# Feed-forward segments of a hybrid decoder step: engine loops written out with constants

### What does this kernel compute?

```python
mod = jax.nn.silu(c) @ p['w_ada'] + p['b_ada']
sh1, sc1, g1, sh2, sc2, g2, sh3, sc3, g3 = jnp.split(mod, N_MOD, axis=-1)
h = modulate(rmsnorm(x, p['g_ffn1']), sh1, sc1)
x = x + 0.5 * g1[:, None, :] * swiglu(h, p['w_up1'], p['w_down1'])   # D_FF = 5632
h = modulate(rmsnorm(x, p['g_mix']), sh2, sc2)
o, new_state = hybrid_mixer(h, ...)
x = x + g2[:, None, :] * o
h = modulate(rmsnorm(x, p['g_ffn2']), sh3, sc3)
x = x + 0.5 * g3[:, None, :] * swiglu(h, p['w_up2'], p['w_down2'])
```

### What does the change do?

The loops on all four engines are gone; every round is emitted by the Python loop, so that step numbers, semaphore counts and addresses are constants. The order of the matmuls, conversions and DMAs of each engine stays. The tests that asked whether a step number is a constant are gone, as it now always is one.

```diff
-        def turns(eng, seg, peel_first=False, peel_last=False, chain=None, links=0):
-
-            n = seg[2]
-            lo, hi = int(peel_first), n - int(peel_last)
-            for i in range(min(lo, n)):
-                yield i, i == n - 1
-            if hi - lo == 1:
-                yield lo, lo == n - 1
-            elif hi > lo:
-
-                if chain is None:
-                    with eng.Fori(lo, hi) as i:
-                        yield i, False
-                else:
-                    with chain.loop(lo, hi, links) as i:
-                        yield i, False
-            for i in range(max(hi, lo), n):
-                yield i, True
+        def turns(seg):
+
+            for i in range(seg[2]):
+                yield i, i == seg[2] - 1
...
-                if isinstance(vec, int) and vec >= SHF:
+                if vec >= SHF:
                     src = w_ada_f[:, k, (vec - SHF) * D:(vec - SHF + 1) * D]
-                elif isinstance(vec, int):
+                else:
                     src = w_ada[:, k, vec * D:(vec + 1) * D]
-                else:
-                    src = w_ada[:, k, bass.ds(vec * D, D)]
...
-                for i, _ in turns(sp, seg, peel_first=s_first == 0 or dynamic_f, peel_last=dynamic_f):
+                for i, _ in turns(seg):
...
-                for i, last in turns(act, seg, peel_first=n == 0, peel_last=differs(n)):
+                for i, last in turns(seg):
...
-                links = per * (1 if kind == "up" else 3 if squares else 1)
-                for i, last in turns(dve, seg, peel_first=n == 0, peel_last=differs(n), chain=ch, links=links):
+                for i, last in turns(seg):
...
-                if before is not None and not (isinstance(before, int) and before == 0):
+                if before:
                     pe.wait_ge(drained[par], before)
...
-                for i, last in turns(pe, seg, peel_first=n == 0):
+                for i, last in turns(seg):
```

More of the change, by code:

```diff
@@ L17 @@
-from contextlib import ExitStack, contextmanager
+from contextlib import ExitStack
 import concourse.bass as bass
@@ L137, in link @@
         self.wait()
[L139 to L146, removed]
 def build(nc, ins, outs):
@@ L454, in ada_load @@
             def ada_load(a, vec, k):
-                if not isinstance(a, int) or a >= 4:
+                if a >= 4:
                     sp.wait_ge(ada_used, a - 3)
-                if isinstance(vec, int) and vec >= SHF:
+                if vec >= SHF:
                     src = w_ada_f[:, k, (vec - SHF) * D:(vec - SHF + 1) * D]
-                elif isinstance(vec, int):
+                else:
                     src = w_ada[:, k, vec * D:(vec + 1) * D]
-                else:
-                    src = w_ada[:, k, bass.ds(vec * D, D)]
                 sp.dma_start(ada[:, k % 4, :], src).then_inc(ada_landed[k % 4], 16)
@@ L470, in _ @@
                 kind, s_first, _, per, vec0, _, _, what = seg
-                dynamic_f = vec0 is not None and vec0 >= SHF
-                for i, _ in turns(sp, seg, peel_first=s_first == 0 or dynamic_f, peel_last=dynamic_f):
+                for i, _ in turns(seg):
                     for k in range(per):
@@ L475, in _ @@
                         for j in range(4):
-                            if not isinstance(s, int) or s >= 1:
+                            if s >= 1:
                                 sp.wait_ge(lo_done, s * 8 + (2 * j - 6))
@@ L600, in hi_piece @@
                 act.wait_ge(w_landed[m // 2], s * 16 + 16)
-                if not isinstance(v, int) or v >= 4:
+                if v >= 4:
                     act.wait_ge(piece_used, v - 3)
@@ L606, in pieces_ahead @@
                 for m in (2 * j + 3, 2 * j + 4):
-                    if m == 3 and isinstance(s, int) and s in NORM_STEPS:
+                    if m == 3 and s in NORM_STEPS:
                         continue
@@ L877, in pieces_ahead @@
                 for m in (2 * j + 3, 2 * j + 4):
-                    if m == 3 and isinstance(s, int) and s in NORM_STEPS:
+                    if m == 3 and s in NORM_STEPS:
                         continue
-                    if m == 10 and isinstance(s, int) and s + 1 in NORM_STEPS:
+                    if m == 10 and s + 1 in NORM_STEPS:
                         continue
@@ L1350, in ada_product @@
                 if k == 0:
-                    if isinstance(vec, int) and vec == 0:
+                    if vec == 0:
                         pe.wait_ge(c_ready, 1)
```

### What did one profiled run look like?

How to read it: one execution, slowest core, us unless ns; L and a number is a source line. 1 busy time by engine, 2 the same in 40 slices (tenths; PEclk the granted TensorE clock), 3 DMA queues, 4 the chain that set the end, 5 groups by cost and what they waited for, 6 DMA issues and landing times.

```text
span 2266.4 us, 40943 instructions
## 1 busy us (share of the span) xinstructions
PE 2142.8 (95%) x17101; PEld 1968.3 (87%) x17101; DVE 1173.7 (52%) x1582; ACT 848.9 (37%) x1031; POOL 126.5 (6%) x146
## 2 busy tenths in 40 slices
PE   5599999999999999989988999999999999999997
PEld 1189999988989998979988898899999988899996
DVE  1454444444434445567788877444545534345555
ACT  0143333333323333346655543333333433233333
POOL 0000000000000000001567000000000000000000
PEclk9799999999999999999999999999999999999998
DMA  9988865678878657757454456865546688775452
GB/s 388 403 303 307 311 229 198 242 273 295 313 278 301 238 195 265 266 168 220 155 171 147 154 181 225 297 231 178 176 148 183 225 327 310 259 265 173 151 182 89
DMA packets 380732, 533.65 MB, mean 235 GB/s; under 512 B 11815, under 2 KB 356783, under 8 KB 357807
## 3 DMA queue, kind: packets, MB, share of 16 engines
q1 hardware_dynamic: 358288, 519.28, 65.9%
q10 hardware_dynamic: 22303, 12.33, 1.9%
HBM read 524.37 MB, written 7.19 MB: 235 GB/s over the span
## 4 chain that ended last, share of the span: by engine, by line
PE 80%; DMA 8%; DVE 7%; ACT 2%; issue 1%; POOL 1%; SPq 1%; ACTq 0%; DVEq 0%; POOLq 0%
PE main L1392 25%; PE main L1393 24%; PE main L1394 24%; DMA ada<-in_w_ada 7%; PE b L1356 6%; DVE w_lo L873 2%; ACT w_hi L603 1%; DMA ada<-in_w_ada_f 1%; DVE ntile L929 1%; DVE h_lo L924 0%; SPq L464 0%; PE b L1341 0%; DVE rec L1187 0%; POOL state L566 0%; DVE rstd L917 0%
## 5 line engine op out<-in xcount | busy, mean ns | idle before, releaser
L873 DVE TENSOR_TENSOR w_lo<-raw,w_hi 128x1024 fp32r<-128x1024 f32 (+2 forms) x720 | 798.6, 1115 | 921.5 <-ACT w_hi L603 916.2
L603 ACT ACTIVATE w_hi<-raw 128x1024 fp32r<-128x1024 f32 (+2 forms) x720 | 685.9, 957 | 1089.8 <-PE main L1394 1082.1
L1392 PE MATMUL main<-h_hi,w_hi 128*128 128x264 f32 x3664 | 1056.2, 288 | 19.3 <-DVE h_lo L924 7.9
L1393 PE MATMUL main<-h_lo,w_hi 128*128 128x264 f32 x3664 | 1048.4, 286 | 0.0
L1394 PE MATMUL main<-h_hi,w_lo 128*128 128x264 f32 x3664 | 1046.4, 286 | 0.0
L1392 PEld LDWEIGHTS main<-h_hi,w_hi 128*128 128x128 f32 x3664 | 696.4, 190 | 47.8 <-issue 31.0
L1393 PEld LDWEIGHTS main<-h_lo,w_hi 128*128 128x128 f32 x3664 | 694.5, 190 | 0.5
L1394 PEld LDWEIGHTS main<-h_hi,w_lo 128*128 128x128 f32 x3664 | 694.3, 189 | 0.0
L1392 PE MATMUL main<-act_hi,w_hi 128*128 128x264 f32 x1408 | 402.2, 286 | 0.0
L1394 PE MATMUL main<-act_hi,w_lo 128*128 128x264 f32 x1408 | 400.4, 284 | 0.0
L1393 PE MATMUL main<-act_lo,w_hi 128*128 128x264 f32 x1408 | 399.9, 284 | 0.0
(11 more groups left out here) (213 smaller groups left out, 731.2 us busy)
## 6 DMA issues: line engine op xcount, KB each, us to landing
raw<-in_w_up SPq DMA_DIRECT2D x176, 1024.0 KB, 5.7
ada<-in_w_ada SPq DMA_DIRECT2D x144, 1024.0 KB, 9.2
raw<-in_w_down SPq DMA_DIRECT2D x96, 768.0 KB, 4.7
raw<-in_w_in SPq DMA_DIRECT2D x36, 1024.0 KB, 5.3
ada<-in_w_ada_f SPq DMA_DIRECT2D x32, 1024.0 KB, 10.8
raw<-in_w_down SPq DMA_DIRECT2D x32, 512.0 KB, 4.4
raw<-in_w_out SPq DMA_DIRECT2D x16, 1024.0 KB, 5.3
state<-in_state_ssm ACTq DMA_DIRECT2D x16, 256.0 KB, 3.2
```

The lines of the kernel that those rows point to most:

```text
L603: A(split_view(w_hi, m, kind), raw_piece(m, kind), ACT.Copy).then_inc(hi_done, 1)
L873: TT(split_view(w_lo, m, kind), raw_piece(m, kind), split_view(w_hi, m, kind).bitcast(F32), ALU.subtract).then_inc(lo_done, 1)
L1392: MM(out, wh, hi[:, k, :], start=k == 0, stop=False)
L1393: MM(out, wh, lo[:, k, :], start=False, stop=False)
```

### How fast was the old version?

| | before |
|---|---|
| time, median of 3 (lowest to highest) | 2269.39 us (2267.48 to 2271.59) |
| the profiled execution | 2268.16 us, span 2266.4 us |
| PE busy | 2142.8 us, 95% |
| DVE, ACT busy | 1173.7 us (52%), 848.9 us (37%) |
| mean granted clock | 0.977 of 2.4 GHz |
| chain that ended last | PE 80%, DMA 8%, DVE 7%, ACT 2%, issue 1% |
| instruction queues q8, q14 | 109 packets, 1.79 MB; 32 packets, 0.26 MB |
| DMA | 533.65 MB, 235 GB/s mean, up to 403 GB/s in a slice |

### What was predicted before the run?

The prediction took TensorE to bound both feed-forward segments; 5.0 + 1.7 + 5.0 + 3.0 = 14.7 us off 2269.4 gave 2255 us, range 2248 to 2265.

### What happened to the run time?

About level: a run takes 0.35% less time than it did.

| | before | after |
|---|---|---|
| time, median of 6 | 2269.81 us (2267.48 to 2271.97) | 2262.47 us (2259.47 to 2264.14) |
| ratio, 95% interval | | 0.9965 (0.9953 to 0.9978) |
| the profiled execution | 2268.16 us, span 2266.4 us | 2264.14 us, span 2262.4 us |
| mean granted clock | 0.977 | 0.976 |
| instruction queue q8 | 109 packets, 1.79 MB | 135 packets, 2.21 MB |

The kernel is 7.3 us faster by the medians. The first view is the chain that ended last of the kernel after: start, length, what. The rows at 662.14 and 1927.64 us stand behind the two jumps where the kernel before stopped.

The account below looks back on a forecast made before the run.

Parts of the forecast that it names:

- these two stops: TensorE idle for "issue" ahead of L1356 where the four-step body jumps back, 661 and 1925 us; 9.1 us in all.
- small loops and register addresses cost nothing: Feed-forward segments: jumps of one-step loops and registers in waits or addresses cost nothing visible; looped steps repeat at 27.2 us.
- the stretch from 1530 to 1730 us: Feed-forward stretch taken as looped one-step bodies of 192 matmuls, with TensorE busy for 200 of 200 us.
- two windows of 5.0 us: Five-microsecond windows at the two jumps, PE working 0.46 or 0.47 us in each; both counted as 5.0 us saved.
- nothing later takes the time back: After the two stops: time saved there stays saved to the end, since TensorE remains the bound; 14.7 us off.
- the term of 4.7 us for the slow clock behind the stops: Steps behind both stops, at clock 0.95 and 0.90, take 28.9 and 30.2 us instead of 27.2; saves 1.7 and 3.0.
- The rival, late fetches of straight code: Over loaded DMA queues, six late fetches stop TensorE 5 us each, about 2285 us; slower by over 0.2%: chance 0.05.
- straight code showed only issue gaps under 1 us: Ground against late fetches: straight stretches of the kernel before show only issue gaps under 1 us on TensorE's products.

### Why was the prediction right in its cause and too large in its sum?

**The cause.** The main cause of the gain is that TensorE no longer stops twice for instructions, 9.1 us in all. The two loops whose body was four steps with modulation products (768 matmuls with weights and 64 modulation products, 832 in all) jumped back to code that was no longer on the chip. Writing out only these two, on TensorE alone, took 2260.5 us against 2269.4 before (ratio 0.9966; the whole change 0.9965). Putting only them back into the changed kernel took 2272.6 us, with 9.6 us of issue waits. The forecast put the gain on these two stops, and named both places.

**Why these two loops.** The forecast left open why the other jumps are free. The length of the body decides. With the third product left out of these two loops both waits for "issue" vanished and the second rounds (655 to 750 us, 1880 to 1965 us) fetched no packet on queue 8, while the kernel before fetched three 16 KB packets in the 19 us behind its first jump and eight in 109 us. A body of 576 matmuls, made by putting three small steps into one round, was free too. The Trainium skill, "Runtime: NRT & Kernel Launch", section "Instruction fetch mechanics", gives TensorE a store of 128 KiB (2048 instructions), filled in 16 KiB blocks, and warns that a taken branch to code outside the window forces a fetch. The traces put the limit near that size but below it: the first round of the long body takes about 109 us in which seven 16 KB packets came (0.11 MB), and it is refetched; the shorter one, with five packets (0.08 MB) in its first round of about 100 us, stays. Why seven blocks are already too many for a store of eight was not measured; what is fetched ahead of the jump may take the room. Nor was it measured how much of the 4.6 us is due to the weights that came at the same time: in the kernel before their queue alone, from 655 to 667 us, kept the DMA engines 99.6% busy. The same section also says that the store is only two 16 KiB lines. For TensorE the traces contradict that: a body of 576 matmuls, 70 us long at one packet in about 15 us, ran its second round with no fetch.

**Small loops and registers.** The forecast that small loops and register addresses cost nothing held on the path: 340.73 us before, 340.72 after in the stretch of the small loops. The forecast took the stretch from 1530 to 1730 us for loops of one step of 192 matmuls throughout; its last part, from about 1683 us on, is the "down" loop with a body of two steps (264 matmuls), where TensorE is busy all the time as well (47 of 47 us).

**The sum.** Forecast were 14.7 us (2255 us), of which the medians show 7.3 (2262.5 us), inside the range of 2248 to 2265. In the two stretches the terms were nearly right: 169.99 to 163.91 and 171.34 to 163.91 us, 13.5 us. The forecast was 1.2 us above that, mostly because it counted two windows of 5.0 us in full, although TensorE worked for 0.46 and 0.47 us in them; idle were 9.1 us. The larger miss, of 6.2 us, lies outside them. The step that failed is the sentence that nothing later takes the time back, and with it the term of 4.7 us for the slow clock behind the stops. It was counted as saved; in the stretches it was, but the clock fell elsewhere. (TensorE's clock has two levels, 1.2 and 2.4 GHz; a figure like 0.92 is the mean over a stretch.) Had the slow spells simply vanished, the mean clock would have gone from 0.976 to about 0.978 (0.05 over 28.9 us and 0.10 over 30.2 us, and the stops themselves, are some 5 us of 2266). It did not: 24 executions of the kernel before average 0.976, the six after 0.976 and the six with the two loops alone written out 0.975.

In the profiled pair the stretch that begins at 1804 us took 41.7 us at clock 0.92 instead of 38.5 at 1.00, the one at 1425 us 40.7 at 0.96 instead of 38.9 at 1.00, and the one with the mixer 678.5 instead of 675.5 us, of which only 1.7 us is more busy time; with the two loops alone written out it took 675.4 us at the same clock of 0.97. Both short ones begin with TensorE waiting for modulation tiles.

Fetching those of the 1804 us place earlier took the wait and the slow clock away there, 6.8 us between 1463 and 1845 us, and the kernel came to 2257.0 us; its mean clock stayed at 0.976 all the same. So the clock loss at this place goes with a wait that the change left in, and the wait does not always bring it: TensorE waited twice for tiles there, 2.9 us in all, in the kernel before, and the clock stayed at 1.00; with only the two loops written out it waited twice, 3.0 us in all, and the clock was 0.92. That removing the stops makes the slow clock more likely was not shown: a kernel that kept the stops had 0.96 and 40.9 us at that place, and the one profiled execution of the kernel before may have been lucky. Why the medians keep only 7.3 us is therefore known in part: the 13.5 us are shown, where the other 6.2 us go is read from single traces.

**The straight code's price.** The rival, late fetches of straight code, did not come: queue 8 moved 2.21 MB instead of 1.79 and no new issue wait of TensorE's matmuls appeared. The ground that the forecast gave, that straight code showed only issue gaps under 1 us, overlooked one: in the straight code of the mixer TensorE waits for "issue" twice, 2.4 us in all and 1.7 us at the longest, and it does so in the kernel after too. But the rest of the change is not free. With the two long loops kept and all else written out the kernel was 3.1 us slower than before; in its trace 1.2 us lie behind the issue of the last store. The last stretch takes 253.0 to 253.5 us in the three traces with SyncE, ScalarE and VectorE written out and 251.8 or 251.9 us in the three with their loops. The rest stays open.

### What carries over to other kernels?

Unroll the loop whose body no longer fits where the engine keeps its instructions, and only that one: look for "issue" in front of the first instruction behind a jump, and for instruction packets that come close together. Short loops on a saturated TensorE cost nothing here. When a stop is removed, do not count the slow clock behind it in full, as long as other waits remain at which the clock can fall: here the removed stops held 9.1 us idle and 4.7 us of slow clock, and the kernel gained 7.3 us.

### What did the runs show of the hardware?

- A jump back over 832 matmuls stopped TensorE for 4.5 to 5.0 us at both places in each of the three kernels that keep it, and brought two or three 16 KB packets within 19 us, instead of about one in 15 us. Jumps over 192, 264, 528 and 576 matmuls cost nothing.
- A stop of 4.6 us was followed by a clock of 0.95 over one step and 0.90 over the other. The Trainium skill, "TensorE: Matmul & The Clock Gate", section "Part 1: The HAM clock gate", says that how much slow work a kernel sees differs from run to run; the spread here agrees with that, as the kernel with only the two loops written out ranged from 2256.9 us at a mean clock of 0.979 to 2265.3 us at 0.973.
- Waits for data of 3.3 us in all, none above 1.5 us, were followed by 3.5 us lost to the slow clock. At the same place two waits, of 1.4 and 1.5 us in both traces, were followed by a clock of 1.00 in one trace and of 0.92 in another.
- With SyncE's, ScalarE's and VectorE's loops written out, an 8 KB packet of instructions arrives behind the last store's issue, in three kernels of three and in none of the three whose loops were kept, and between the kernels before and after the end comes 1.2 us later. Whether the one causes the other was not tried.
